# Hybrid convolution and pooling layer: a pooling projection ahead of the first convolution, its norm behind a gate

### What does this kernel compute?

```python
def mixer(h, conv_hist, pool_hist, pos0, ...):
    proj = einsum('btd,de->bte', h, w_in)          # D_MODEL 2048 -> 3 x 1024
    a, gate, xb = the three parts of proj
    u = a * sigmoid(gate)
    u_full = concatenate([conv_hist, u], axis=1)
    c = depthwise_causal_conv(u_full, w_dw, b_dw)  # width 31
    c = silu(head_layernorm(c, ln_g, ln_b))        # 8 heads of 128
    p = multiscale_pool(pool_hist, xb, pos0, w_pool, pool_scale)
    y = einsum('bte,ed->btd', concatenate([c, p], axis=-1), w_out)
    ...
xp = xp + mixer(rmsnorm(xp)); xp = xp + sq_relu_mlp(rmsnorm(xp)); y = rmsnorm(xp)
```

### What does the change do?

In `MAIN`, the projection `("x", 6)` moves ahead of `("cv", 0)`, and `("ln", 0)` moves behind `("g", 3)`. GpSimd's plain wait for the copies of chunk 0 becomes `load_hist(3)`, which has the same wait inside and then requests the history of chunk 3, ahead of five weight blocks; in the loop, the request at `cv` 0 is dropped and those at `cv` 1 to 4 stay. The order of the chunks in the weights (`CHUNKS`) is unchanged. Since SyncE goes through `MAIN` too, its load of the pooling history for the third pooling chunk, issued at `("x", 6)`, now comes before the copies for chunk 1, issued at `("cv", 0)`.

```diff
--- before.py
+++ after.py
@@ -43,7 +43,7 @@
 PASSES = [(0, 320), (320, 288), (608, 256), (864, 224)]
 
 FIRST = [("g", 0), ("g", 1), ("a", 0), ("a", 1), ("g", 2)]
-MAIN = [("a", 2), ("x", 7), ("cv", 0), ("x", 6), ("ln", 0), ("g", 3), ("a", 3), ("cv", 1), ("pm", 3), ("g", 4), ("ln", 1),
+MAIN = [("a", 2), ("x", 7), ("x", 6), ("cv", 0), ("g", 3), ("ln", 0), ("a", 3), ("cv", 1), ("pm", 3), ("g", 4), ("ln", 1),
         ("a", 4), ("cv", 2), ("x", 5), ("ln", 2), ("x", 4), ("cv", 3), ("g", 5), ("ln", 3), ("a", 5), ("cv", 4), ("pm", 2),
         ("g", 6), ("ln", 4), ("a", 6), ("x", 3), ("cv", 5), ("g", 7), ("ln", 5), ("a", 7), ("cv", 6), ("x", 2), ("ln", 6),
         ("x", 1), ("pm", 1), ("x", 0), ("cv", 7), ("pm", 0), ("ln", 7)]
@@ -452,7 +452,7 @@
             load_hist(2)
             for j, tb in GATE_ORDER[6:9]:
                 sig_times_rs(j, tb)
-            eng.wait_ge(s_r, 64)
+            load_hist(3)
             for n in range(5):
                 load_w(NR + n)
             eng.dma_start(out=WP, in_=wpool_d.rearrange("p (g k d) -> p g k d", g=4, k=2)).then_inc(s_wp, 16)
@@ -464,7 +464,7 @@
                 if kind in "gax":
                     load_w(NR + n)
                     n += 1
-                if kind == "cv" and j + 3 < 8:
+                if kind == "cv" and 1 <= j < 5:
                     load_hist(j + 3)
             for b in range(NR + n, 168):
                 load_w(b)
```

### Where does the old version spend its time?

One profiled execution on the slowest core, in us unless ns is written; L12 is line 12 of the kernel. 1 busy time (PEld: TensorE's weight loads), 2 busy tenths in 40 slices (PEclk: granted clock), 3 DMA queues, 4 the chain that ended last, 5 costly groups with the idle time before them and its releaser, 6 DMA issues.

```text
span 1301.7 us, 25996 instructions; the slowest of 8 cores (1298.3 to 1301.7 us)
## 1 busy us (share of the span) xinstructions
PE 1256.2 (97%) x9443; PEld 767.1 (59%) x9544; DVE 682.1 (52%) x1085; ACT 411.6 (32%) x698; POOL 159.2 (12%) x236
## 2 busy tenths in 40 slices
PE   4999999999999999999999999999999999999995
PEld 1544545444444446855864784585477468558785
DVE  4657766644435575544534644553464455345356
ACT  4635665463342101400420240041033014103575
POOL 1222021000000000000000000000000000000263
PEclk9999999999999999999999999999999999999998
DMA  9979765597148444444454454354344444444626
GB/s 209 216 140 230 145 141 114 115 283 140 34 71 134 69 78 76 72 82 68 79 82 76 71 87 77 65 85 78 67 81 82 70 76 83 80 67 82 98 82 195
DMA packets 43786, 136.12 MB, mean 105 GB/s; under 512 B 4576, under 2 KB 14944, under 8 KB 43104
## 3 DMA queue, kind: packets, MB, share of 16 engines
q0 software_dynamic: 25488, 89.73, 42.1%
q1 hardware_dynamic: 18176, 44.73, 12.2%
HBM read 201.37 MB, written 12.11 MB: 164 GB/s over the span
## 4 chain that ended last, share of the span: by engine, by line
PE 90%; issue 3%; DVE 2%; DMA 2%; ACT 1%; SPq 1%; DVEq 0%; POOL 0%; ACTq 0%; POOLq 0%
PE psum L685 35%; PE psum L634 28%; PE psum L497 10%; PE psum L611 9%; PE psum L671 4%; PE psum L566 2%; DMA arena<-xs 1%; DMA arena<-w_in 1%; PE psum L590 1%; DMA arena<-arena 0%; DVE arena L1252 0%; DVE arena L1035 0%; DVE arena L1041 0%; DVE arena L951 0%; ACT arena L923 0%
## 5 line engine op out<-in xcount | busy, mean ns | idle before, releaser
L685 PE MATMUL psum<-arena 128*128 128x512 bf16 (+5 forms) x3144 | 470.4, 310 | 4.8 <-ACT arena L732 1.2
L685 PEld LDWEIGHTS psum<-arena 128*128 128x128 bf16 x3200 | 251.9, 98 | 224.4 <-issue 3.5
L634 PE MATMUL psum<-arena 128*128 128x272 bf16 x3136 | 365.5, 279 | 0.9
L634 PEld LDWEIGHTS psum<-arena 128*128 128x128 bf16 x3136 | 305.9, 98 | 58.6 <-issue 2.7
L1142 DVE TENSOR_TENSOR arena<-psum,arena 128x512 f32<-128x512 f32 (+1 forms) x384 | 192.6, 532 | 268.5 <-PE psum L685 215.6
L497 PE MATMUL psum<-arena 128*128 128x512 bf16 (+1 forms) x1046 | 165.4, 318 | 4.8 <-DMA arena<-w_in 1.8
L880 ACT ACTIVATE arena<-psum 128x272 f32<-128x272 f32 x56 | 22.2, 397 | 417.1 <-PE psum L634 401.0
L497 PEld LDWEIGHTS psum<-arena 128*128 128x128 bf16 x1056 | 83.2, 98 | 87.2 <-issue 9.4
L611 PE MATMUL psum<-arena 128*128 128x512 bf16 (+1 forms) x754 | 117.4, 316 | 1.2 <-ACT arena L842 0.4
L889 ACT ACTIVATE arena<-psum 128x544 f32<-128x544 f32 x56 | 34.9, 624 | 201.2 <-DVE arena L1227 201.2
L611 PEld LDWEIGHTS psum<-arena 128*128 128x128 bf16 x768 | 57.6, 98 | 61.0 <-issue 0.5
(11 more groups left out here) (83 smaller groups left out, 840.4 us busy)
## 6 DMA issues: line engine op xcount, KB each, us to landing
arena<-w_up POOLq DMA_DIRECT2D x64, 512.0 KB, 6.3
arena<-w_down POOLq DMA_DIRECT2D x64, 512.0 KB, 7.4
arena<-arena SPq DMA_DIRECT2D x32, 400.0 KB, 7.2
arena<-w_in POOLq DMA_DIRECT2D x24, 512.0 KB, 11.3
arena<-xr SPq DMA_DIRECT2D x4, 2176.0 KB, 14.0
arena<-xs SPq DMA_DIRECT2D x16, 512.0 KB, 11.5
arena<-w_out POOLq DMA_DIRECT2D x16, 512.0 KB, 6.7
y<-arena SPq DMA_DIRECT2D x4, 640.0 KB, 3.2
```

The costliest lines, as they stand in the source:

```text
L634: ins = eng.matmul(bank(b, SUB), lhs[:, c, :], rhs[:, c, :], start=(first and c == 0), stop=(c == 7), skip_group_check=not first)
L685: ins = eng.matmul(bank(b, n), lhs, ATP[f // 2][:, f % 2, c0:c0 + n], start=(f == 0), stop=(f == 7))
```

### How fast was the old version?

| what | value |
|---|---|
| time, median of 3 runs | 1304.44 us (1303.56 to 1306.38) |
| the profiled execution's own time | 1302.79 us |
| its span, slowest core | 1301.7 us |
| PE busy | 1256.2 us (97%) |
| DVE, ACT, POOL busy | 682.1, 411.6, 159.2 us |
| PE's share of the chain that ended last | 90% |

### Faster or slower?

The kernel now needs 0.63% more time.

The changed kernel took 1312.38 us (median of 4 runs) against 1304.74 us of the kernel before, run beside it: a ratio of 1.0063, with a 95% interval of 1.0049 to 1.0077. It is slower by 0.6%, and the time lies above the predicted range. In some executions the cores of one die run at a lower clock and take longer; the medians here are of all executions, the ratios leave those out.

A forecast was written before the change was run, and what follows sets the result against it. The prediction took TensorE, running nearly without a gap, to bound the kernel around the change. It summed -1.5 (first wait gone) + 4 (late copies) - 0.3 (small waits hidden) to +2.2 us, or 1306.6 us, range 1303.0 to 1310.0.

The forecast's parts named there:

- the gain: Before the first convolution: TensorE's 1.53 us wait for copies goes, and everything up to the second convolution moves ahead by 1.5 us.
- that gain alone: Strongest way to end not slower: later copies land within 16 us, before 110, leaving only the 1.5 us gain, 1302.8 us.
- the mechanism of the loss: Second convolution's copies are requested later: the first convolution ends at 93.8 instead of 87.7, and pooling history precedes them on SyncE.
- the landing of the copies: For the second convolution: last copy, estimated near 108, moves by 6.4 us to 114, some 4 us after TensorE wants it.
- the clock: At the second convolution: the late copies were priced at 4 us, with no term in the sum for TensorE's clock.
- the history of chunk 3 ahead of the weights: In the weight queue: this history, requested first, delays the weights by about one microsecond, within their slack.
- norm and gate: Around the first convolution: the two only trade places, and their inputs should be ready; no time was given.
- smaller waits: Term of the sum: small waits that the stall before the second convolution hides, -0.3 us.

### Why was the prediction wrong?

**The main cause.** The change made the kernel 0.6% slower, 1312.38 against 1304.74 us, where the prediction had 1303.0 to 1310.0. Putting the second pooling projection ahead of the first convolution made that convolution end 6 us later, counted from the start of the projection ahead of both, and with it the request for the copies of the second convolution, which overwrite its input. These copies share the DMA engines with eight weight blocks and the pooling weights, and they land too late: TensorE, which had not waited for them before, now waits 8.44 us. With that projection alone put back behind the convolution, this wait was gone. With the later weight blocks held back until the copies had landed, all orders as in the changed kernel, the copies took 13.3 us instead of 24.3 us and the wait was gone; the ratio to the kernel before fell from 1.0063 to 1.0010 (1.0000 to 1.0020). With the old order of projection, norm and gate put back into the changed kernel, it took 1303.67 us against 1303.64 us of the kernel before.

**Right: the gain.** The prediction let the wait of 1.53 us ahead of the first convolution go, and it went. (Its figure for that gain alone, 1302.8 us, should read 1302.9: 1304.44 less 1.53.)

**Right: the mechanism of the loss.** It said that the copies for the second convolution would be requested some 6 us later and would then be missed. The request could go 20.8 us behind the start of the third value projection (87.70 - 66.88) before, and 26.8 us (92.87 - 66.06) behind it in the changed kernel.

**The step that failed: the landing of the copies.** The prediction took the landing before (estimated at 108 us), moved it by 6.4 us and had a wait of 4 us; the wait measured 8.44 us. That step assumed that the copies would take as long as before. They took longer, since the pooling history, formerly behind them, now passed ahead of them in the same queue: with the copies put ahead of it again, they landed 21.1 us after the first convolution's end instead of 24.6 us, and the wait fell from 8.44 to 4.90 us. The prediction had seen that the history now goes first on SyncE and had asked only when SyncE would reach the copies, not what the history costs in the DMA queue behind it. The wait then comes to 6.0 (later request) + 1.5 (TensorE there earlier) + 3.5 (history ahead) - 2.6 (slack before) = 8.4 us. The slack is an estimate: before, the copies were due 44.5 us behind the start of the third value projection, and 20.8 + 21.1 us behind it is when they landed if they took as long as in the run with the copies ahead of the history.

**Why 3.5 us and not 1.3.** By its 152 KB the history would have cost 1.3 us, at the 0.12 MB/us that this queue moved with copies in it. But the queue gets its turns by packets: beside the weights it moved 71 packets in 2 us with the history in it (0.09 MB) and 82 with the copies in it (0.24 MB), and the weight queue 73 and 81. The 128 short rows of the history thus cost the turns of 128 long rows of the copies. With the history loaded as 256 rows of half the length, the same 152 KB, the wait was 3.2 us longer, 11.61 us. The Trainium skill, on the page "DMA: Bandwidth & Descriptors", section "Queues, rings and completion order", says that each DMA engine goes round the queues that have work, a packet at a time. The trace agrees, by the packets that the profile counts (71 to 73), here about one row each.

**The second step that failed, a term missing from the sum: the clock.** The prediction priced the wait by its length alone. TensorE did 0.05 us of work in 8.40 us, its granted clock fell to a mean of 0.66 of full speed, and the convolution behind the wait ran at a mean of 0.64, largely at 1.2 instead of 2.4 GHz, and took 6.15 us instead of 3.99 us: 2.16 us on top. With the copies put ahead of the history the wait was 4.90 us and the convolution took 6.39 us, so the shorter wait cost as much clock. With no wait it took 3.99 us.

**Right: the history of chunk 3 ahead of the weights.** The prediction gave it a microsecond within the slack. With that request put back behind the weights, the ratio to the kernel before stayed at 1.0059 (1.0042 to 1.0076); with that request alone moved, and the old order, it was 1.0001 (0.9991 to 1.0010).

**Wrong, but hidden: norm and gate.** The prediction held that they only trade places, with their inputs ready. With the projection alone put back, TensorE waited 1.51 us for VectorE's gate, and the gate projection behind the second convolution started 3.91 us after that convolution's end instead of 2.45 us, as ScalarE was still at the norm and read the convolution late; the ratio was 1.0024. With the weight blocks held back, in the changed order, the same wait for ScalarE was 1.21 us. In the changed kernel it does not show: the second convolution started at 117.48 us, and ScalarE was done with the norm at 112.61. So with copies in time this order would not have kept the whole gain of 1.5 us.

Together: -1.5 (first wait) - 0.5 (the rest behind the second convolution) + 8.4 (second wait) + 2.2 (clock) = 8.6 us, where the prediction had -1.5 - 0.3 (smaller waits) + 4 = 2.2 us. From the start of the third value projection to the output projection, core 2 measured 8.53 us more.

### What carries over to other kernels?

When an engine's work moves ahead of a step that frees a buffer, move every transfer that waits for that buffer by the same amount, and compare its landing with its new due time; here 1.5 us of gain stood against 2.6 us of slack and a request that came 6 us later. Price a transfer that gets in front of another in a shared queue by its rows, not by its bytes alone. Price a wait of TensorE by its length plus the clock it loses, read from the granted clock of the stretch. And look behind a long wait for a shorter one that it hides: here 1.2 us for ScalarE came to light when the 8.4 us went.

### What did the runs show of the hardware?

- SyncE's hardware queue beside GpSimd's full weight queue got about as many packets as that one at three row lengths: at 1216 bytes a row 71 to 73 packets and 0.09 MB in 2 us, at 3200 bytes 82 to 81 and 0.24 MB, at 608 bytes 86 to 88 and 0.05 MB.
- The same four copies, with the pooling history ahead of them, landed 13.3 us after their request with most of the weights held back, and 24.3 us after it with the weight queue full.
- A wait of 4.9 us and one of 8.4 us cost the convolution behind them about the same: 6.39 and 6.15 us, against 3.99 us at the full clock. Behind a wait of 2.49 us a convolution took 5.67 us, behind one of 1.85 us 3.99 us.
